# Attention over the memory: the queries' norm moved from the queries to the scores, and turns one step later

**Profiler page.** The page is one execution under the profiler, slowest core; times in us unless marked ns, Lnnn a source line. Parts: engine busy times, 40 slices in busy tenths (PEclk is TensorE's granted clock), DMA queues, the critical chain, the costliest instruction groups (busy, mean ns, idle before and its releaser), DMA issues.

```text
span 2320.8 us, 25939 instructions
## 1 busy us (share of the span) xinstructions
PE 2241.7 (97%) x10458; PEld 1833.7 (79%) x10458; DVE 1447.2 (62%) x1959; ACT 1121.8 (48%) x1667; POOL 199.7 (9%) x235
## 2 busy tenths in 40 slices
PE   8999999999999999999999999979999999989999
PEld 6888877888888887778888887547887888877887
DVE  6655665655565577655556776876556555576556
ACT  6545565544455457545444444133444444364443
POOL 0000000000000020000003941720000000010000
PEclk9999999999999999999999999979999999999999
DMA  7666533566656552426656565215664656526553
GB/s 266 208 187 215 161 118 121 182 186 186 215 187 188 184 193 73 160 91 200 186 187 204 184 188 181 73 64 178 188 187 169 197 188 187 172 83 199 184 188 127
DMA packets 111144, 396.55 MB, mean 171 GB/s; under 512 B 13232, under 2 KB 14000, under 8 KB 110896
## 3 DMA queue, kind: packets, MB, share of 16 engines
q1 hardware_dynamic: 111024, 394.90, 53.2%
HBM read 393.80 MB, written 1.05 MB: 170 GB/s over the span
## 4 chain that ended last, share of the span: by engine, by line
PE 87%; DVE 8%; ACT 3%; DMA 1%; issue 0%; POOL 0%; SPq 0%; DVEq 0%; ACTq 0%
PE bank L557 26%; PE bank L559 26%; PE bank L558 26%; PE bank L605 2%; DVE wlo L1699 2%; PE bank L616 2%; PE bank L674 1%; PE bank L660 1%; ACT whi L1121 1%; PE bank L898 1%; PE bank L649 0%; DMA raw<-in_w_ple_g 0%; DVE ds_work L2417 0%; DVE ab_B L2274 0%; ACT L1174 0%
## 5 line engine op out<-in xcount | busy, mean ns | idle before, releaser
L1699 DVE TENSOR_TENSOR wlo<-raw,whi 128x1024 fp32r<-128x1024 f32 (+2 forms) x718 | 872.8, 1252 | 237.4 <-ACT whi L1121 235.5
L1121 ACT ACTIVATE whi<-raw 128x1024 fp32r<-128x1024 f32 (+2 forms) x718 | 721.0, 1049 | 198.2 <-DMA raw<-in_w_w 88.8
L557 PE MATMUL bank<-whi,XH 128*128 128x512 f32 (+2 forms) x1840 | 729.2, 396 | 7.4 <-DVE wlo L1699 6.8
L559 PE MATMUL bank<-whi,XL 128*128 128x512 f32 (+2 forms) x1840 | 716.1, 389 | 0.0
L558 PE MATMUL bank<-wlo,XH 128*128 128x512 f32 (+2 forms) x1840 | 715.0, 389 | 0.0
L557 PEld LDWEIGHTS bank<-whi,XH 128*128 128x128 f32 x1840 | 348.0, 189 | 80.6 <-issue 14.1
L559 PEld LDWEIGHTS bank<-whi,XL 128*128 128x128 f32 x1840 | 347.3, 189 | 72.3
L558 PEld LDWEIGHTS bank<-wlo,XH 128*128 128x128 f32 x1840 | 348.2, 189 | 66.5
L557 PE MATMUL bank<-whi,HH 128*128 128x512 f32 x704 | 276.3, 393 | 0.0
L559 PE MATMUL bank<-whi,HL 128*128 128x512 f32 x704 | 274.8, 390 | 0.0
L558 PE MATMUL bank<-wlo,HH 128*128 128x512 f32 x704 | 274.5, 390 | 0.0
(11 more groups left out here) (405 smaller groups left out, 2099.7 us busy)
## 6 DMA issues: line engine op xcount, KB each, us to landing
raw<-in_w_w SPq DMA_DIRECT2D x264, 512.0 KB, 3.5
raw<-in_w_gu_pre SPq DMA_DIRECT2D x88, 512.0 KB, 3.9
raw<-in_w_gu_post SPq DMA_DIRECT2D x88, 512.0 KB, 3.5
raw<-in_w_dn_pre SPq DMA_DIRECT2D x44, 512.0 KB, 3.5
raw<-in_w_dn_post SPq DMA_DIRECT2D x44, 512.0 KB, 3.5
raw<-in_w_x_kv SPq DMA_DIRECT2D x32, 512.0 KB, 4.0
raw<-in_w_sbg_in SPq DMA_DIRECT2D x20, 512.0 KB, 3.8
raw<-in_w_x_q SPq DMA_DIRECT2D x16, 512.0 KB, 4.6
```

The lines of the kernel that those rows point to most:

```text
L557: pe.e.matmul(o, xh, hi[:, k, :], start=kt == 0, stop=False)
L559: m = pe.e.matmul(o, xl, hi[:, k, :], start=False, stop=kt == kts - 1)
L1121: act.e.activation(whi[v % SLOTS][:, 0:n], raw[v % SLOTS][:, 0:n], ACT.Copy).then_inc(*hi_ok.did(v))
L1699: dve.e.tensor_tensor(wlo[v % SLOTS][:, 0:n], raw[v % SLOTS][:, 0:n], whi[v % SLOTS][:, 0:n].bitcast(F32), ALU.subtract).then_inc(*lo_ok.d ...
```

**Old kernel.**

- median of three runs: 2323.79 us (2322.87 to 2325.57)
- the profiled execution: 2322.58 us, span 2320.8 us
- TensorE matmul busy: 2241.7 us, 97% of the span
- VectorE busy: 1447.2 us, 62%
- ScalarE busy: 1121.8 us, 48%
- mean granted TensorE clock: 0.988
- TensorE busy, 372 to 405 us (memory attention, layer 0): 27.80 of 33 us, granted clock 0.90
- TensorE busy, 881 to 940 us (causal attention): 56.80 of 59 us, granted clock 1.00
- TensorE busy, 2050 to 2090 us (sparse attention): 32.90 of 40 us, granted clock 1.00

**Task.**

```python
def _rmsnorm(x, g):
    y = x * lax.rsqrt(jnp.mean(x * x, axis=-1, keepdims=True) + EPS)
    return y * g
...
# _memory_cross_attention, per head of 256 columns
q = _rmsnorm(h @ wq, q_gain)                  # h is itself a normalised row of x
k = _rmsnorm(m @ wk, k_gain)
p = softmax(q @ k.T / 16)                     # 1/16 = 0.0625 = 256 ** -0.5
x = x + (p @ v) @ wo
```

**Patch.** For the memory attention, VectorE now writes query times gain to XQ, without the norm. ScalarE squares the queries afterwards, and the factor of each row and head (1/16, the row's root and the norm) is kept in QS. It multiplies the negated row maxima and is the scale of the exponential. The factors of heads 0 and 1 are made at step 5 of x_q, those of heads 2 and 3 after the flush that follows x_q. In every attention, the turns of a finished group of output columns, which stood at the start of the next step, now stand at its end, on all three engines.

```diff
@@ attend, on TensorE, ScalarE and VectorE alike (pe_piece, act_piece, dve_piece)
             for i in range(heads + 3):
-                for x in turns:
-                    pe_piece(*x)
-                turns = []
+                due, turns = turns, []
...
+                for x in due:
+                    pe_piece(*x)
                 yield i
@@ pe_memory
-            for i in pe_run(f"x_q{l}", lhs_of(f"xm{l}"), lambda c, t: [(dve_ok, ("xq", l, c, j, t)) for j in range(2)],
+            for i in pe_run(f"x_q{l}", lhs_of(f"xm{l}"), lambda c, t: [(act_ok, ("xqs", l, c, t, 1))],
@@ act_attend
-                                             scale=1.0 if biased else 0.0625, accum_out=rs[:, t, i:i + 1])
+                                             scale=1.0 if biased else QS[int(name[2])][:, t, i:i + 1], accum_out=rs[:, t, i:i + 1])
@@ act_memory
+                    act.wait_ge(dve_ok, ("root", f"xm{l}"))
                     for j in range(2):
-                        act.wait_ge(pe_ok, (f"x_q{l}", c, t))
-                        act.wait_ge(pe_ok, *([("xq", l, c - 1, j)] if c else [("xk", l, 2), ("xk", l, 3)]))
-                        act.wait_ge(dve_ok, ("root", f"xm{l}"))
-                        act.e.activation(XQ[l][:, j, t, :], b[:, j * 256:(j + 1) * 256], ACT.Square, bias=0.0, scale=root[:, t:t + 1],
-                                         accum_out=st[:, 8 + 2 * t + j:9 + 2 * t + j]).then_inc(*act_ok.did(("xqs", l, c, t, j)))
-                    act_sqrt(st[:, 8 + 2 * t:10 + 2 * t], ("xq", l, c, t))
+                        act.wait_ge(dve_ok, ("xq", l, c, 1, t))
+                        act.wait_ge(act_ok, squares[j])
+                        squares[j] = ("xqs", l, c, t, j)
+                        act.e.activation(junk[:, j, 0:256], b[:, j * 256:(j + 1) * 256], ACT.Square, bias=0.0, scale=root[:, t:t + 1],
+                                         accum_out=QS[l][:, t, 2 * c + j:2 * c + j + 1]).then_inc(*act_ok.did(squares[j]))
 
             for i in act_run(f"x_q{l}", out, lambda c, tiles: [(None, ("xq", l, c))]):
+                if i == 5:
+                    act_sqrt(QS[l][:, :, 0:2], ("xq", l, 0))
                 if i in (6, 7):
                     next(heads)
             act_flush()
+            act_sqrt(QS[l][:, :, 2:4], ("xq", l, 1))
@@ dve_attend
-                        dve.e.tensor_scalar(nm[:, i, :], nm[:, i, :], 0.0625, None, ALU.mult).then_inc(*dve_ok.did(("max", name, i)))
+                        dve.wait_ge(dve_ok, ("qs", int(name[2]), i // 2))
+                        dve.e.tensor_tensor(nm[:, i, :], nm[:, i, :], QS[int(name[2])][:, :, i], ALU.mult).then_inc(*dve_ok.did(("max", name, i)))
@@ dve_memory
                 for t in tiles:
-                    b, v = banks.of[(f"x_q{l}", c), t], st[:, 8 + 2 * t:10 + 2 * t]
-                    dve.wait_ge(act_ok, ("xqs", l, c, t, 0), ("xqs", l, c, t, 1))
-                    dve_var(v, 1.0 / 256, 1e-6, ("xq", l, c, t))
-                    dve.wait_ge(dve_ok, ("rstd", "xq", l, c, t))
-                    dve.wait_ge(dve_ok, ("root", key))
-                    dve.e.tensor_scalar(v, v, root[:, t:t + 1], None, ALU.mult).then_inc(*dve_ok.did())
-                    dve.wait_ge(dve_ok, dve_ok.now())
-                    dve.wait_ge(row_in[f"xq{l}"], 0)
+                    b = banks.of[(f"x_q{l}", c), t]
                     for j in range(2):
-                        dve.e.scalar_tensor_tensor(out=XQ[l][:, j, t, :], in0=b[:, j * 256:(j + 1) * 256], scalar=v[:, j:j + 1], in1=qg,
-                                                   op0=ALU.mult, op1=ALU.mult).then_inc(*dve_ok.did(("xq", l, c, j, t)))
+                        dve.wait_ge(pe_ok, (f"x_q{l}", c, t))
+                        dve.wait_ge(pe_ok, *([("xq", l, c - 1, j)] if c else [("xk", l, 2), ("xk", l, 3)]))
+                        dve.e.tensor_tensor(XQ[l][:, j, t, :], b[:, j * 256:(j + 1) * 256], qg, ALU.mult).then_inc(*dve_ok.did(("xq", l, c, j, t)))
+
+            def factors(c):
+
+                v = QS[l][:, :, 2 * c:2 * c + 2]
+                dve.wait_ge(act_ok, ("xqs", l, c, 0, 1), ("xqs", l, c, 1, 1))
+                dve_var(v, 1.0 / 256, 1e-6, ("xq", l, c))
+                dve.wait_ge(dve_ok, ("rstd", "xq", l, c))
+                dve.wait_ge(dve_ok, ("root", key))
+                dve.e.scalar_tensor_tensor(out=v, in0=v, scalar=0.0625, in1=root[:, :].unsqueeze(2).broadcast_to([128, 2, 2]), op0=ALU.mult,
+                                           op1=ALU.mult).then_inc(*dve_ok.did(("qs", l, c)))
 
             for i in dve_run(f"x_q{l}", out, lambda c, tiles: [(None, ("xq", l, c))]):
+                if i == 5:
+                    factors(0)
                 if i in (6, 7):
                     next(heads)
             dve_flush()
+            factors(1)
```

More of the change, by code:

```diff
@@ L342, in attend_tiles @@
                     sb(name + "nm", [128, heads, 2], F32, s), sb(name + "rs", [128, 2, heads], F32, s))
-        H, M, XK, XV, XQ, XQT, XO, AT, PL = {}, {}, {}, {}, {}, {}, {}, {}, {}
+        H, M, XK, XV, XQ, XQT, QS, XO, AT, PL = {}, {}, {}, {}, {}, {}, {}, {}, {}, {}
         with ExitStack() as block1:
@@ L401, in build @@
                         row(f"xq{l}", d["xmem_q_gain"][l], s2)
+                        QS[l] = sb(f"xm_qs{l}", [128, 2, 4], F32, s2)
                         AT[f"xm{l}"] = attend_tiles(f"xm{l}", 4, 512, s2)
@@ L1241, in act_attend @@
             for i in range(heads + 3):
-                for x in turns:
-                    act_piece(*x)
-                turns = []
+                due, turns = turns, []
                 if 2 <= i < heads + 2:
@@ L1258, in act_attend @@
                     turns = [(ATT_PIECE[name], (i - 3) // hpb, t) for t in range(2)]
+                for x in due:
+                    act_piece(*x)
                 yield i
@@ L1878, in dve_attend @@
             for i in range(heads + 3):
-                for x in turns:
-                    dve_piece(*x)
-                turns = []
+                due, turns = turns, []
                 if i < heads:
@@ L1919, in dve_attend @@
                         turns.append((key, g, t))
+                for x in due:
+                    dve_piece(*x)
                 yield i
@@ L1957, in out @@
             def out(c, tiles):
+                dve.wait_ge(row_in[f"xq{l}"], 0)
                 for t in tiles:
-                    b, v = banks.of[(f"x_q{l}", c), t], st[:, 8 + 2 * t:10 + 2 * t]
-                    dve.wait_ge(act_ok, ("xqs", l, c, t, 0), ("xqs", l, c, t, 1))
-                    dve_var(v, 1.0 / 256, 1e-6, ("xq", l, c, t))
-                    dve.wait_ge(dve_ok, ("rstd", "xq", l, c, t))
-                    dve.wait_ge(dve_ok, ("root", key))
-                    dve.e.tensor_scalar(v, v, root[:, t:t + 1], None, ALU.mult).then_inc(*dve_ok.did())
-                    dve.wait_ge(dve_ok, dve_ok.now())
-                    dve.wait_ge(row_in[f"xq{l}"], 0)
-                    for j in range(2):
-                        dve.e.scalar_tensor_tensor(out=XQ[l][:, j, t, :], in0=b[:, j * 256:(j + 1) * 256], scalar=v[:, j:j + 1], in1=qg,
-                                                   op0=ALU.mult, op1=ALU.mult).then_inc(*dve_ok.did(("xq", l, c, j, t)))
+                    b = banks.of[(f"x_q{l}", c), t]
+                    for j in range(2):
+                        dve.wait_ge(pe_ok, (f"x_q{l}", c, t))
[9 more added lines that the diff above has]
+                                           op1=ALU.mult).then_inc(*dve_ok.did(("qs", l, c)))
             for i in dve_run(f"x_q{l}", out, lambda c, tiles: [(None, ("xq", l, c))]):
+                if i == 5:
+                    factors(0)
                 if i in (6, 7):
```

**Effect.** The kernel needs nearly the same time, 0.43% less.

The changed kernel takes 2313.68 us (median of five runs, 2312.59 to 2315.99) against 2323.79 us before. The ratio is 0.9957, with a 95% interval from 0.9946 to 0.9968: faster by 10.1 us.

The account below looks back on a forecast made before the run. TensorE was taken to set the time nearly everywhere, with gains only where it waits. Savings of 5.3 us per layer, taken as 5.0, twice, plus 0.8 us in the sparse attention, gave 2313 us, between 2306 and 2319.5.

Parts of the forecast that it names:

- The clock stays up, which saves 1.7 us on the scores: Memory attention: a shorter, broken gap should leave TensorE's clock up, saving 1.7 us on eight score matmuls.
- The waits for the queries, 3.4 us, shrink to 1.5 us, 1.9 us saved: Memory attention, second half's query transposes: gain-only products shorten TensorE's waits of 2.00 and 1.36 us; 1.9 us saved.
- the faster transposes save 0.9 us: Memory attention: with the clock up, the seven query transposes, 1.75 us before, save 0.9 us.
- The later turns save the wait of 0.85 us: Memory attention, first output half: turns now follow the next head's values and should cost no wait, before 0.85 us.
- a forecast of 5.3, taken as 5.0: Memory attention, each of two layers: the savings make 5.3 us per layer, taken as 5.0, twice.
- The 0.8 us forecast for the sparse attention: Sparse attention: 0.8 us saved for a similar wait, one of three that sum to 2.5 us.
- The causal attention should not move: Causal attention: no change in time expected.
- The way to slower: Between scores and exponentials: late root, two table changes, TensorE dry longer, clock falls; near 2329 us; slower chance 0.03.
- Nothing gives it back: Behind the attention: no saving is lost again, as weights for the projection that follows are already loaded.

**Why the prediction was right in its sum, and where its steps missed.**

The main cause: the squares, root and reciprocal of the queries' norm stood on the path of the attention over the memory, and taking them off shortens the two attentions by 3.9 and 3.7 us. With the norm moved and the turns left alone, the stage from the second head's scores to the last turns took 20.80 us instead of 24.68 and 24.52, and the kernel 2318.04 us instead of 2323.76 (ratio 0.9975, 0.9965 to 0.9985). The turns add 1.4 us in each of these attentions and 1.2 us in the sparse one; alone they took the kernel to 2321.07 us, which timing could not tell from before (ratio 0.9996, 0.9987 to 1.0005).

- The clock stays up, which saves 1.7 us on the scores: right. The eight score matmuls took 1.96 instead of 3.60 us. That it was the clock is shown by the kernel before with TensorE's idle time filled by unused transposes: the queries came as late as before, yet the eight matmuls took 1.97 us at a granted clock of 1.00, and the stage shrank by 1.62 and 1.45 us in the two layers. So of the 3.9 us that the norm brings in the first layer, 1.6 are clock.
- The waits for the queries, 3.4 us, shrink to 1.5 us, 1.9 us saved, and the faster transposes save 0.9 us: this step failed in what it takes to be the path. The waits shrank more, to 0.69 us, and the transposes took 0.98 instead of 1.75 us; but neither sets when the next scores start. With the wait filled, the transposes were as fast, and the third head's scores still started 7.98 us behind the second head's (7.97 before). They start 0.14 us behind the end of the second head's exponential, which has to be through with their bank. So a new wait of 1.39 us appeared in the changed kernel, and 2.24 us of earlier start is all that came of the forecast 1.9 + 0.9 = 2.8 us. It came because the second head's row maxima no longer stand behind the norm on VectorE. With another scratch bank for these scores they started another 1.03 us earlier, and 0.22 us was left of it at the end of the stage.
- The later turns save the wait of 0.85 us: right, but mis-sized: 1.43 us, from the turn of the second head's weights to the end of the stage (13.27 us before, 11.84 after, and the same 11.84 with the later turns alone). The eight transposes of these turns also ran in one go, 1.04 instead of 1.45 us, and the restart behind the wait went with it.
- The errors cancel: 2.24 + 1.64 + 1.43 = 5.31 us in the first layer, against a forecast of 5.3, taken as 5.0. That the sum comes out so close is luck: one part was 0.56 us too large, another 0.58 us too small.
- The 0.8 us forecast for the sparse attention were 1.2 us: waits of 1.44 and 0.15 us ahead of the turns vanished, the waits for the exponentials fell from 2.05 to 1.62 us, and 0.8 us were given back as a wait for transposed weights. "The causal attention should not move" missed: it grew by 0.4 us, from 54.6 to 55.0 us, with the turns alone as well, where a wait for the transposed weights grew from 0.84 to 1.27 us.
- The way to slower, that the late root makes TensorE run dry: it did not. The root, two table loads of 1.28 us and the factors lie between 384.66 and 388.38 us, and the third head's exponentials behind them end at 389.60 us. TensorE has the third and fourth heads' scores and the first head's values to do from 385.23 us on, and turns the third head's weights at 390.92 us without a wait. The slack is small elsewhere: with the scores on another bank, TensorE waited 0.51 us for the copy behind that root.
- "Nothing gives it back" held for the loads: in the 30 us from the last turns on, TensorE waits for no weights. The stages gained 11.3 us, the kernel 10.1 us by its medians. In the profiled executions two untouched stretches with a lower clock lost 1.4 us (the turns ahead of the causal attention) and 1.6 us (the projection ahead of the sparse one), and small shifts elsewhere brought 1.3 us. Why the clock falls there in one execution and not in another, or stays down longer, is open.

**What to carry to other kernels.**

A wait that the profile puts down to one producer can have another one close behind it, here a bank still being read; before the whole wait is booked as a gain, the second releaser has to be looked up too. When the idle time of TensorE lowers its clock, the price is paid after the wait: filling the idle time with useless transposes separates the two, and here the clock was 1.6 of 3.9 us. A scale that belongs to a row commutes with a product over columns, so it can be applied where it is no longer in anyone's way.

**What the runs showed of the hardware.**

- The exponential became slower with the scale of each row in SBUF instead of a constant. The tile view of ScalarE (min/median/max ns), before:

```profile
L1254 ACT ACTIVATE xm0S<-bank,xm0nm x8: 462/470/476, 378.3 to 395.1; 128x256 f32<-128x256 f32 x8
```

and after:

```profile
L1253 ACT ACTIVATE xm0S<-bank,xm0nm,xm_qs x8: 553/564/582, 378.0 to 390.9; 128x256 f32<-128x256 f32 x8
```

  That is 94 ns each, and two of them stand ahead of the third head's scores. The Trainium skill, page "ScalarE: Activation LUTs", section "What ACT_TABLE_LOAD costs", says that every pointer operand of 128x1 adds about 93 ns to an activation; the trace agrees.
- Waits alike in length did not have like effects on the clock. Two waits of 2.00 and 1.36 us with one transpose between them slowed what followed in all four stages that had them (seven transposes took 1.75 us, 0.98 us where the wait was filled). After one wait of about 2.8 us, the clock of the turns ahead of the causal attention was 1.00 in two of six executions and 0.90 in four. After one wait of 2.64 us behind the causal attention it was 1.00 in three executions and 0.84 in three, and in the sparse attention, with one wait of 2.14 us, 1.00 in three and 0.94 or 0.95 in three.
- TensorE fell to the lower level without any wait as well: in or right behind a run of 48 matmuls of 72 columns that followed each other every 0.11 us, in all six executions.
